# Mixer, first norm and latent attention: value units before query units, and a new order of levels, attention, taps and state products

## What was changed

The convolution units of the values (V0, V1) are loaded, projected and passed through taps before those of the queries (Q0, Q1). On TensorE the levels, the attention of groups 1 to 3, the turns of the values, the query products and their sums stand in a new order, and `values_out` uses one bank for both halves of the tokens. ScalarE does its exponentials, scalings, copies, taps and splits in another order; VectorE does the value rows between levels and the splits of Q0+3 and Q1+3 behind the last level. In the first norm ScalarE squares both rows of tokens and VectorE scales the first; the second row is scaled in halves by both. In latent attention the first half of the score products of group 2 stands ahead, by pairs of heads, and the output of a group stands before the scores or the down projection that it followed. The functions values, keys, queries and decayed are defined earlier, with `values` reading `DT[1]` where it read `ps[tb]`. No other work is added or left out.

```diff
--- before.py
+++ after.py
@@ -139,7 +139,7 @@
                 unit(cols(w_in, 0, HD, 0), cols(w_in, 2 * HD, HD, HD), cols(w_in, HD, HD, 2 * HD), cols(w_in, 3 * HD, HD, 3 * HD))
-                for c0 in (1280, 1536, 2304, 2560, 3072):
+                for c0 in (2304, 2560, 1280, 1536, 3072):
                     unit(cols(w_in, c0))
...
@@ -398,21 +398,24 @@
             gain_act(act)
-            act.wait_ge(n_rstd, 1)
-            nc.scalar.mul(XN[:, 0, :], X[:, 0, :], stat[:, 6:7]).then_inc(n_xa, 1)
+            act.wait_ge(x_in[1], 16)
+            nc.scalar.activation(act_tmp[:, 2:4, :].rearrange("p a b -> p (a b)"), X[:, 1, :], ACT.Square, scale=D ** -0.5,
+                                 accum_out=stat[:, 2:3]).then_inc(n_sv, 1)
             half_split_hi(act, 0, 0)
+            act.wait_ge(n_rstd, 2)
+            nc.scalar.mul(XN[:, 1, 0:512], X[:, 1, 0:512], stat[:, 7:8]).then_inc(n_xa, 1)
+            norm_hi(act, 0, gain, range(0, 4))
             half_split_hi(act, 0, 1)
-            norm_hi(act, 0, gain)
+            norm_hi(act, 0, gain, range(4, KT))
             half_split_hi(act, 1, 0)
...
-            dve.wait_ge(x_in[1], 16)
-            nc.vector.scalar_tensor_tensor(act_tmp[:, 2:4, :].rearrange("p a b -> p (a b)"), X[:, 1, :], 1.0 / D, X[:, 1, :],
-                                           ALU.mult, ALU.mult, accum_out=stat[:, 2:3]).then_inc(n_sv, 1)
+            dve.wait_ge(n_rstd, 1)
+            nc.vector.tensor_scalar(XN[:, 0, :], X[:, 0, :], stat[:, 6:7], None, ALU.mult).then_inc(n_xv, 1)
             dve.wait_ge(n_rstd, 2)
-            nc.vector.tensor_scalar(XN[:, 1, :], X[:, 1, :], stat[:, 7:8], None, ALU.mult).then_inc(n_xv, 1)
+            nc.vector.tensor_scalar(XN[:, 1, 512:D], X[:, 1, 512:D], stat[:, 7:8], None, ALU.mult).then_inc(n_xv, 1)
             half_split_lo(dve, 0, 0)
...
@@ -477,12 +480,12 @@
-        def norm_hi(act, n, gain):
+        def norm_hi(act, n, gain, tiles=range(KT)):
             if n == 0:
...
                 act.wait_ge(par_ok, 2)
-            for t in range(KT):
+            for t in tiles:
                 if t < 4 or n in UNSCALED:
...
@@ -550,7 +553,9 @@
             for tb in range(TB):
-                pe.wait_ge(n_xv if tb else n_xa, 1)
+                pe.wait_ge(n_xv, tb + 1)
+                if tb:
+                    pe.wait_ge(n_xa, 1)
                 for t in (0, 4, 1, 5, 2, 6, 3, 7):
...
@@ -1449,6 +1454,15 @@
+        def at_part(gr, heads, m):
+            for h in heads:
+                b = h // 4 if gr.tb == 0 else h // 2
+                h0 = heads_of(gr, b)[0]
+                mm = nc.tensor.matmul(score_bank(gr, b)[:, (h - h0) * gr.n:(h - h0 + 1) * gr.n], gr.q(h)[m], gr.k(h)[m],
+                                      start=m == 0 and h == h0, stop=m == 1, skip_group_check=True)
+            return mm
         def at_turn(pe, gr):
...
@@ -1704,12 +1718,15 @@
             at_out(pe, gs[0])
+            pe.wait_ge(m_qn, 3)
+            at_part(gs[2], (0, 1), 0)
             at_turn(pe, gs[1])
             pe.wait_ge(m_qn, 4)
+            at_part(gs[2], (2, 3), 0)
             pe.wait_ge(m_rq, 4)
-            at_scores(pe, gs[2])
+            at_part(gs[2], range(NH), 1).then_inc(a_s, 1)
+            at_out(pe, gs[1])
             at_scores(pe, gs[3])
-            at_out(pe, gs[1])
...
@@ -1721,11 +1738,11 @@
             at_turn(pe, gs[3])
+            down_tb(u0 + 10, acts[1], 1, True)
+            at_out(pe, gs[3])
             pe.wait_ge(lo_ready, u0 + 12)
...
             down_tb(u0 + 11, acts[2], 0, False)
-            at_out(pe, gs[3])
-            down_tb(u0 + 10, acts[1], 1, True)
             pe.wait_ge(a_ol, a0 + 4)
...
@@ -1776,13 +1793,13 @@
             at_exp(act, gs[1])
+            at_scale(act, gs[1])
             queries(3)
-            at_scale(act, gs[1])
+            at_copy(act, gs[1])
             at_hi(act, gs[0])
             split_hi(act, u0 + 10)
-            at_copy(act, gs[1])
+            at_hi(act, gs[1])
             at_exp(act, gs[2])
-            at_hi(act, gs[1])
             at_scale(act, gs[2])
...
@@ -2023,10 +2040,10 @@
         LAST = LEVELS
-        QB, K0, K1, ZB, KB, VB, KAVA, QA, Q0, Q1, V0, V1, Z1, O0 = range(14)
-        CONVS = ((K0, ps[1], kT, 0, 4), (K1, ps[0], kT, 2, 6), (Q0, ps[1], qT, 0, 0), (Q1, ps[0], qT, 2, 2),
-                 (V0, ps[1], vT, 0, 8), (V1, ps[0], vT, 2, 10))
+        QB, K0, K1, ZB, KB, VB, KAVA, QA, V0, V1, Q0, Q1, Z1, O0 = range(14)
+        CONVS = ((K0, ps[1], kT, 0, 4), (K1, ps[0], kT, 2, 6), (V0, ps[1], vT, 0, 8), (V1, ps[0], vT, 2, 10),
+                 (Q0, ps[1], qT, 0, 0), (Q1, ps[0], qT, 2, 2))
         KEYS = (ps[4], ps[5])
...
@@ -2039,7 +2056,7 @@
             pool.dma_start(dnr[:], I["dn_norm"][0].partition_broadcast(P)).then_inc(d_in, 16)
-            pool.wait_ge(landed[KB % RAW], landed_at[KB])
+            pool.wait_ge(landed[VB % RAW], landed_at[VB])
             pool.wait_ge(n_tr, n_tr_count[n] + 4)
...
@@ -2089,8 +2106,8 @@
             up_by_tile(pe, ps[0], u0 + QB, ready)
+            start_pe(pe)
             up_by_tile(pe, ps[1], u0 + K0, None)
-            start_pe(pe)
             unit_in(K1)
...
@@ -2190,52 +2207,58 @@
+            def values_out(tb):
+                pe.wait_ge(d_si, 3)
+                if tb:
+                    pe.wait_ge(d_vt, tb)
+                rows_out(DT[1], vT, tb, d_vr)
             for tb in range(TB):
...
             pe.wait_ge(e_p, 5)
-            feature_half(Q0, ps[1], 0)
+            feature_half(V0, ps[1], 0)
             level_front(1)
...
             at_scores(pe, gs[1])
+            feature_half(V0, ps[1], 1)
+            level_back(1)
+            feature_half(V1, ps[0], 0)
+            level_front(2)
+            feature_half(V1, ps[0], 1)
+            level_back(2)
+            at_turn(pe, gs[1])
+            pe.wait_ge(d_c, 18)
+            feature_half(Q0, ps[1], 0)
+            level_front(3)
+            at_out(pe, gs[1])
             feature_half(Q0, ps[1], 1)
-            level_back(1)
+            level_back(3)
+            pe.wait_ge(a_ol, gs[1].g + 1)
+            at_scores(pe, gs[2])
+            values_out(0)
+            level_front(4)
+            pe.wait_ge(d_c, 24)
             feature_half(Q1, ps[0], 0)
-            level_front(2)
-            at_turn(pe, gs[1])
+            level_back(4)
             feature_half(Q1, ps[0], 1)
-            at_out(pe, gs[1])
-            level_back(2)
-            pe.wait_ge(d_c, 18)
-            feature_half(V0, ps[1], 0)
-            at_scores(pe, gs[2])
-            level_front(3)
-            feature_half(V0, ps[1], 1)
-            level_back(3)
             at_turn(pe, gs[2])
-            pe.wait_ge(d_c, 24)
-            feature_half(V1, ps[0], 0)
-            level_front(4)
-            pe.wait_ge(a_ol, gs[1].g + 1)
+            level_front(5)
+            values_out(1)
             at_out(pe, gs[2])
-            feature_half(V1, ps[0], 1)
-            level_back(4)
+            level_back(5)
             pe.wait_ge(a_ol, gs[2].g + 1)
             at_scores(pe, gs[3])
+            last_front()
             pe.wait_ge(d_c, 30)
             token_half(Z1, ps[1], 0)
-            level_front(5)
+            last_back()
             token_half(Z1, ps[1], 1)
-            pe.wait_ge(d_c, 36)
-            pe.wait_ge(d_si, 4)
-            rows_out(ps[0], vT, 0, d_vr)
-            level_back(5)
-            pe.wait_ge(e_p, 7)
-            rows_out(ps[1], vT, 1, d_vr)
-            at_turn(pe, gs[3])
             def query_keys(tb):
-                pe.wait_ge(v_dc, LAST)
+                pe.wait_ge(d_si, 4)
+                if tb:
+                    pe.wait_ge(u_c, 3)
                 for h, g, hs in heads(tb):
...
@@ -2246,21 +2269,15 @@
-            last_front()
-            for tb in range(TB):
-                query_keys(tb)
-            last_back()
-            pe.wait_ge(d_si, 5)
-            pe.wait_ge(a_pt, gs[3].nb0 + gs[3].tb + 1)
-            query_sums(0)
-            query_sums(1).then_inc(d_qk, 1)
             pe.wait_ge(v_u, 2 * LAST + 2)
...
             pe.wait_ge(d_kt, TB + 1)
-            products(ps[1], kbg, Em, 1, u_p)
+            products(DT[1], kbg, Em, 1, u_p)
+            at_turn(pe, gs[3])
+            query_keys(0)
...
@@ -2305,13 +2322,18 @@
             turn(DT[0], At, 0, d_at)
+            query_keys(1)
+            pe.wait_ge(d_si, 5)
+            query_sums(0)
+            query_sums(1).then_inc(d_qk, 1)
+            pe.wait_ge(c_s, 1)
+            state_w()
             pe.wait_ge(d_qa, 2)
             turn(DT[1], At, 1, d_at)
-            pe.wait_ge(u_c, 3)
-            pe.wait_ge(c_s, 1)
-            state_w()
             pe.wait_ge(d_qd, 1)
+            pe.wait_ge(e_p, 7)
             state_out()
+            pe.wait_ge(d_c, 36)
             inside(0)
...
@@ -2321,16 +2343,18 @@
             inside(1)
-            early_parts(4)
+            early_parts(6)
             pe.wait_ge(f_o, 2)
```

(166 more changed lines are left out.)

## The program it belongs to

```python
def hybrid_token_mixer(h, w_in, swa_sinks, dn_conv_w, dn_a_log, dn_dt_bias, dn_norm, w_out, slopes_swa, slopes_moba):
    proj = h @ w_in
    qa, ka, va, qb, kb, vb, qkv_c, z_c, b_c, a_c = jnp.split(proj, split_at, axis=-1)
    o_a = swa_sink_attention(qa, ka, va, swa_sinks, slopes_swa)
    o_b = moba_attention(qb, kb, vb, slopes_moba)
    qkv_c = jax.nn.silu(causal_depthwise_conv(qkv_c, dn_conv_w))
    qc, kc, vc = jnp.split(qkv_c, 3, axis=-1)
    qc, kc = l2_norm(qc), l2_norm(kc)
    beta = jax.nn.sigmoid(b_c)
    g = -jnp.exp(dn_a_log) * jax.nn.softplus(a_c + dn_dt_bias)
    o_c = gated_delta_rule(qc, kc, vc, g, beta)
    o_c = rms_norm(o_c, dn_norm) * jax.nn.silu(z_c)
    return jnp.concatenate([o_a, o_b, o_c], axis=-1) @ w_out

def gated_delta_rule(q, k, v, g, beta):
    ...
    L = jnp.where(strict, jnp.einsum('bhnid,bhnjd->bhnij', k_beta, k) * decay, 0.0)
    rhs = jnp.concatenate([v * beta[..., None], k_beta * jnp.exp(g)[..., None]], axis=-1)
    sol = lax.linalg.triangular_solve(L + jnp.eye(C), rhs, left_side=True, lower=True, unit_diagonal=True)
    u, w = sol[..., :dv], sol[..., dv:]
    a_intra = jnp.einsum('bhnid,bhnjd->bhnij', q, k) * decay
    ...
    def step(state, xs):
        v_new = u_c - jnp.einsum('bhcd,bhde->bhce', w_c, state)
        o = jnp.einsum('bhcd,bhde->bhce', qd_c, state) + jnp.einsum('bhij,bhje->bhie', a_c, v_new)
        state = state * jnp.exp(gl_c)[..., None, None] + jnp.einsum('bhcd,bhce->bhde', kd_c, v_new)
        return state, o

def chunk_causal_mla_attention(q_nope, q_pe, k_nope, k_pe, v):
    def one_block(args):
        s = (jnp.einsum('bqhd,bkhd->bhqk', qn_b, k_nope) + jnp.einsum('bqhd,bkd->bhqk', qp_b, k_pe)) * scale
        s = jnp.where(chunk_mask(q_idx, k_idx)[None, None], s, jnp.finfo(jnp.float32).min)
        return jnp.einsum('bhqk,bkhd->bqhd', jax.nn.softmax(s, axis=-1), v)
    ...
```

## The kernel as it stood

| what | before |
|---|---|
| time, median of 3 runs | 956.54 us (956.24 to 958.02) |
| the profiled execution: its time, its span | 956.23 us, 954.3 us |
| TensorE busy (share of the span) | 932.3 us (98%) |
| TensorE weight loads | 822.7 us (86%) |
| VectorE busy | 665.5 us (70%) |
| ScalarE busy | 512.3 us (54%) |
| split_lo of a unit (L237), VectorE | 146 times, 2265 ns each |
| split_hi of a unit (L223), ScalarE | 147 times, 1896 ns each |
| HBM, over the span | 171 GB/s |

### Profiler output for the unedited kernel

The page is one execution under the profiler, slowest core; times in us unless marked ns, Lnnn a source line. Parts: engine busy times, 40 slices in busy tenths (PEclk is TensorE's granted clock), DMA queues, the critical chain, the costliest instruction groups (busy, mean ns, idle before and its releaser), DMA issues.

```text
span 954.3 us, 14790 instructions
## 1 busy us (share of the span) xinstructions
PE 932.3 (98%) x5853; PEld 822.7 (86%) x5853; DVE 665.5 (70%) x857; ACT 512.3 (54%) x692; POOL 30.6 (3%) x48
## 2 busy tenths in 40 slices
PE   8999999999999999999999999999999999999997
PEld 8998887988888878899988888888998788888885
DVE  5766856798988887676668665657767585655664
ACT  5864764756666566443346444445747564444443
POOL 2100001100000000000000000001000000000000
PEclk9999999999999999999999999999999999999999
DMA  9942224655656546555546555655453455656531
GB/s 299 265 134 94 89 68 152 224 177 178 218 177 219 177 133 204 194 177 177 166 143 216 196 177 189 204 181 178 117 157 133 133 193 190 202 188 191 204 132 45
DMA packets 118399, 164.26 MB, mean 172 GB/s; under 512 B 14510, under 2 KB 96875, under 8 KB 118219
## 3 DMA queue, kind: packets, MB, share of 16 engines
q1 hardware_dynamic: 116731, 158.52, 51.2%
q0 software_dynamic: 1312, 4.68, 1.7%
q10 hardware_dynamic: 304, 0.33, 0.1%
HBM read 162.47 MB, written 1.05 MB: 171 GB/s over the span
## 4 chain that ended last, share of the span: by engine, by line
PE 93%; ACT 3%; DVE 2%; issue 1%; DMA 0%; POOL 0%; POOLq 0%; DVEq 0%; ACTq 0%
PE ps L281 19%; PE ps L283 19%; PE ps L282 19%; PE ps L992 19%; PE ps L989 9%; PE ps L1449 1%; PE ps L1470 1%; PE ps L1333 1%; PE ps L543 1%; ACT act_tmp L2363 1%; PE ps L1459 1%; DVE w_lo L237 0%; ACT act_tmp L1499 0%; DMA X<-in_x_dram 0%; PE ps L2083 0%
## 5 line engine op out<-in xcount | busy, mean ns | idle before, releaser
L237 DVE TENSOR_TENSOR w_lo<-raw,w_hi 128x2048 fp32r<-128x2048 f32 (+1 forms) x146 | 330.4, 2265 | 120.5 <-ACT w_hi L223 120.3
L223 ACT ACTIVATE w_hi<-raw 128x2048 fp32r<-128x2048 f32 x147 | 278.6, 1896 | 103.4 <-PE ps L283 100.1
L992 PE MATMUL ps<-hT,w_hi 128*128 128x512 f32 x768 | 241.2, 395 | 0.0
L989 PEld LDWEIGHTS ps<-hT,w_lo 128*128 128x128 f32 x768 | 144.0, 188 | 33.5
L281 PE MATMUL ps<-w_hi,act_hi 128*128 128x512 f32 x416 | 162.9, 391 | 0.0
L283 PE MATMUL ps<-w_lo,act_hi 128*128 128x512 f32 x416 | 162.0, 389 | 0.0
L282 PE MATMUL ps<-w_hi,act_lo 128*128 128x512 f32 x416 | 161.9, 389 | 0.0
L989 PE MATMUL ps<-hT,w_lo 128*128 128x256 f32 x768 | 151.1, 278 | 0.0
L281 PE MATMUL ps<-hT,w_hi 128*128 128x256 f32 x424 | 122.3, 288 | 1.4 <-DVE hT L502 0.9
L282 PE MATMUL ps<-hT,w_lo 128*128 128x256 f32 x424 | 119.9, 283 | 0.0
L283 PE MATMUL ps<-hT,w_hi 128*128 128x256 f32 x424 | 119.8, 283 | 0.0
(11 more groups left out here) (336 smaller groups left out, 1017.3 us busy)
## 6 DMA issues: line engine op xcount, KB each, us to landing
raw<-in_mlp_w_dram SPq DMA_DIRECT2D x64, 1024.0 KB, 5.2
raw<-in_w_up_dram SPq DMA_DIRECT2D x22, 1024.0 KB, 5.0
raw<-in_a_w_in_dram SPq DMA_DIRECT2D x16, 1024.0 KB, 5.3
raw<-in_w_in_dram SPq DMA_DIRECT2D x11, 1024.0 KB, 7.1
raw<-in_w_down_dram SPq DMA_DIRECT2D x11, 1024.0 KB, 4.9
raw<-in_a_w_out_dram SPq DMA_DIRECT2D x8, 1024.0 KB, 4.8
raw<-in_w_out_dram SPq DMA_DIRECT2D x4, 1024.0 KB, 5.0
raw<-in_b_w_o_dram SPq DMA_DIRECT2D x4, 1024.0 KB, 4.9
```

The lines of the kernel that those rows point to most:

```text
L223: nc.scalar.activation(w_hi[:, s, 0:n], raw[:, r, 0:n], ACT.Copy).then_inc(hi_ready, 1)
L237: nc.vector.tensor_tensor(w_lo[:, s, 0:n], raw[:, r, 0:n], w_hi[:, s, 0:n].bitcast(F32), ALU.subtract).then_inc(lo_ready, 1)
L989: nc.tensor.matmul(banks[:, b + t, S:2 * S], w_l[:, k, t * P:(t + 1) * P], hT[:, k, 0, :], start=k == 0, stop=False, skip_group_check=True)
L992: mm = nc.tensor.matmul(banks[:, b + t, :], w_h[:, k, t * P:(t + 1) * P], hT[:, k, :, :].rearrange("p x s -> p (x s)"), start=False, stop= ...
```

## Forecast, written ahead of the run

The prediction took TensorE, busy 98% of the span, as the bound. Gains of 3.8 (mixer), 0.4 (first norm) and 2.6 (latent attention) sum to 6.8 us off 956.5; with 0.5 us kept back this gives 950.2 us, range 947.6 to 954.2.

## On the chip

The edit saved 1.0% of the run time.

The changed kernel takes 946.83 us (median of 4 runs, 946.76 to 947.98) against 956.67 us of the kernel before beside it (median of 4, 956.24 to 958.02): a ratio of 0.9898, with a 95% interval of 0.988 to 0.9915. The profiled execution took 946.77 us, its span is 944.8 us.

What follows compares the result with a forecast made beforehand.

Steps and rivals of the forecast that it cites:

- 3.7 us are three waits of the turns for ScalarE's scaling, and the new order fills them: Mixer's second half: 3.7 us of TensorE's idle time are three waits before turns; products and half a projection unit fill them.
- the mixer's term: Mixer's second half: of 4.6 us that TensorE idles in three stretches of 10 us, 3.8 us come back.
- The term for latent attention: Latent attention: TensorE idles 3.45 us in 40; moving group 2's output and half a down projection returns 2.6 us.
- The term for the first norm: Kernel start: TensorE first waits for XN, which takes ScalarE 1147 ns to write and VectorE 753 ns; 0.4 us back.
- The reserve of 0.5 us: Whole kernel: 0.5 us kept off the gains for waits that only show once the others are gone.
- The clause on ScalarE's crowded end: Mixer: query products, sums and the zs Silu leave the crowded end of ScalarE's chain, within the 3.8 us expected back.
- The feared stall of 6 to 8 us: Mixer's tail: VectorE's two late weight splits and delayed query sums stall it, giving about 958.5 us; chance of slower 0.05.

## Looking back

### Why the prediction was right in direction and short in size

**What gave the time.** TensorE has the same 932 us of work in both kernels, and the kernel is bound by it, so every stall taken away counted in full. Of 9.5 us of span, 5.06 came in the mixer between the first turn of level 1 and the next norm, 3.72 in latent attention and 0.79 ahead of level 1, of which 0.6 are the first norm's and 0.2 the mixer's. With latent attention alone put back the kernel took 950.61 us (3.8 more), with the first norm alone put back 947.42 us (0.6 more), and with the mixer put back its stretch was 89.41 us again instead of 84.29.

**The main cause: TensorE no longer stands before turns of probabilities and other small steps; in the mixer its own new order did that.** A turn of probabilities needs scores, VectorE's maximum, ScalarE's exponentials, VectorE's reciprocal and ScalarE's scaling, and TensorE needs work of its own for that time. The change puts more of it between. From the first score product to the turn of groups 1, 2 and 3 TensorE took 11.5, 7.6 and 12.5 us before, waits of 1.9, 0.9 and 1.0 us included, and takes 13.2, 9.3 and 13.3 us now, without a wait. From the first score product to the end of the scaling the old kernel took 11.4, 7.5 and 12.4 us and the changed one takes 11.6, 8.8 and 11.8. So the new orders of ScalarE and VectorE brought the scaling nearer in group 3 alone, by 0.6 us. Timeline of its scores, scaling and turn, before and then after:

```profile
110.41 1.99 PE L1449 MATMUL ps<-union 128*128 128x256 f32 x8
...
122.90 1.09 PE L1459 MATMUL ps<-ident,act_tmp 128*128 128x128 f32 x8 [0.95 <-ACT act_tmp L2363]
```

```profile
108.80 1.99 PE L1454 MATMUL ps<-union 128*128 128x256 f32 x8
...
118.90 1.70 ACT L2387 ACTIVATE act_tmp<-act_tmp,a_mx 128x256 f32<-128x256 f32 x4
...
122.06 1.04 PE L1473 MATMUL ps<-ident,act_tmp 128*128 128x128 f32 x8
```

With the turn of group 1 put ahead of 24 products and half a level, TensorE stalled 2.0 us in front of it and the mixer stretch grew by 2.10 us. With the turn of group 2 one half unit earlier it grew by 2.48 us, with that of group 3 ahead of the products of the inverse by 1.32 us. ScalarE's and VectorE's orders were the new ones in all three, so they are not enough without TensorE's. The first move made alone in the old kernel took the stall away: TensorE reached its next wait 1.75 us sooner, and five of seven executions lay about 1.8 us below the fastest ones of the old kernel. The profiled one kept only 0.3 us of it, as TensorE's granted clock fell for 3.5 us behind the next waits. So the step "3.7 us are three waits of the turns for ScalarE's scaling, and the new order fills them" was right. Whether TensorE's new order would give all of it beside the old orders of ScalarE and VectorE was not run.

**The step that failed: the mixer's term, 3.8 us forecast, 5.06 measured.** The sum took idle time from three stretches of 10 us, 4.6 us, and left out 0.77 us from 90 to 100 us and 0.30 us in two others: 5.7 us from 80 to 140 us in all. Then it kept 0.8 us as staying behind, about what did stay (1.0 us). And the idle column is itself short: a product's end is modelled, and stalls put back one by one showed 2.02, 2.44 and 1.09 us of idle and cost 2.10, 2.48 and 1.32 us. Over the mixer the idle column fell by 4.7 us and the stretch by 5.06. So of the 1.3 us that the term lacks, 1.1 are the idle time left out and 0.4 the modelled ends, less 0.2 that stayed beyond the 0.8.

**The term for latent attention failed as well: 2.6 us forecast, 3.72 measured.** The forecast saw the waits of 1.4, 1.4 and 0.6 us, which went, and came back when this part was undone. It then took back 2.6 of 3.45 us idle without naming a wait that would stay. Only 0.15 us stayed, and the idle column understated this part too, by 0.4 us. Its two reasons, the output of the second group ahead of the last scores and half a down projection ahead of the third group's use, bear on the two waits before down projections. The old kernel's wait of 1.4 us at 741.9 us is the clearest: TensorE waited for the output of the second group to pass through ScalarE and VectorE, and that output now starts 28.7 us behind the rotary product instead of 33.4. For the wait of 1.4 us before the turn of the second group the forecast gave no reason, and there another engine has a share: counted from that rotary product, at 705.12 us before and 699.32 us after, ScalarE's scaling ended at 27.2 us before and ends at 26.4 us now, since it stands ahead of ScalarE's work on the queries, and the first four early score products fill 0.6 us. Timeline rows of that scaling, before and then after:

```profile
730.59 1.70 ACT L2363 ACTIVATE act_tmp<-act_tmp,a_mx 128x256 f32<-128x256 f32 x4
```

```profile
724.00 1.71 ACT L2387 ACTIVATE act_tmp<-act_tmp,a_mx 128x256 f32<-128x256 f32 x4 [0.29 <-DVE a_mx L2381]
```

These shares are read from the traces; this part was put back only as a whole.

**The term for the first norm, 0.4 us forecast, 0.6 measured, for a reason half missed.** The forecast priced ScalarE's 1147 ns against VectorE's 753 ns. The other half is GpSimd: its power of a 128x1 column took 1.42 us while VectorE squared the second row of tokens, and 0.57 us when ScalarE did the squaring instead. The first transpose came 1.2 us earlier than with this part put back, of which about half was lost again before the mixer's levels.

**The reserve of 0.5 us** for waits that appear once others are gone was not needed as a deduction: new waits of 0.7 and 0.3 us are already within the 5.06 us. Of the 3.4 us by which the forecast was too slow, 1.3 are the mixer's term, 1.1 that of latent attention, 0.5 this reserve and 0.4 the stretch ahead of level 1; each of the four was too cautious.

**The clause on ScalarE's crowded end was wrong in part.** It said that moving the query products, their sums and the gate's Silu out of the crowded end of ScalarE's work was part of the gain. With the squares of the queries, the copy of z and the gate's Silu moved ahead of ScalarE's copies again in the changed kernel, the mixer stretch grew by 0.10 us: it held nothing there. In the old kernel one piece of it did, as a turn of rows at 121.3 us waited 0.64 us for the copy of z. What does matter in the changed kernel is which table ScalarE has loaded: with the queries' Silu ahead of the exponentials one more load of 1.28 us was needed later, and the kernel took 948.43 us, 1.6 us more, by way of the gate, VectorE and the row turn at 144 us. The query products and sums were not moved back by themselves.

**The feared stall of 6 to 8 us** by two late weight splits on VectorE did not come: the splits ran from 118.0 to 122.5 us, and VectorE then still waited 1.5 us for the query products. TensorE shows no wait from there to the turn of rows at 142.2 us, and there one of 0.3 us.

**What stays open.** The three turns moved one by one cost 5.9 us together, more than the mixer's gain; the places tried for groups 2 and 3 are not those of the old kernel, so these costs do not say how the gain splits. Nor was it measured apart what came from the turns and what from the old waits of 0.8 us for VectorE's level 3, 0.6 us before the turn of rows and 0.2 us before the query products. The order of values before queries was not tried alone.

### What to carry to other kernels

When one engine is busy 98% of the span, list its waits and ask for each whether work that is ready can stand in front of it. Where the new order does fill a wait, count it in full, and add something for the modelled ends, rather than rounding down at each step. Price the distance between a producer and its consumer on the bound engine first. The order on the other engines comes second, and is not nothing: here, by the traces, an earlier scaling took 0.8 us from a wait in latent attention, and a table load that one move added cost 1.6 us by way of an engine that works in order.

### What the runs showed of the hardware

**GpSimd slows beside a VectorE instruction with two inputs in SBUF, the on-chip memory.** In the first norm the same power of a 128x1 column took 0.57 us with VectorE idle and 1.42 us beside VectorE's squaring of 1.23 us. In the changed mixer GpSimd's power of a 128x4 column took 1.04 us the first time, with VectorE idle, and 2.99 us the second, beside a weight split of 2.28 us. The chain of work that ended last passes through both (its rows give 1.05 and 3.00 us):

```profile
134.34 1.05 POOL dd L2071
...
137.71 3.00 POOL dd L2071
```

The Trainium skill, GPSIMD Engine Reference, section 1 (Specifications), states that GpSimd's SBUF interfaces are shared with VectorE, with contention for VectorE instructions that have two SBUF inputs. Both cases here are of that kind, and the traces agree.

**TensorE's clock rose at different moments in executions of nearly the same start.** Each execution issues 18 warm products behind the transpose of the gain. Timeline of the changed kernel, and then of the one with the turn of group 1 put back, whose start is the same code:

```profile
5.06 0.24 PE L358 MATMUL ps<-ident,act_f 8*128 8x8 f32 x1 [0.22 <-DMA act_f<-in_mix_pre_norm_dram]
5.23 2.83 PE L372 MATMUL ps<-ident 128*128 128x128 f32 x18
```

```profile
5.36 0.24 PE L358 MATMUL ps<-ident,act_f 8*128 8x8 f32 x1 [0.52 <-DMA act_f<-in_mix_pre_norm_dram]
5.53 4.21 PE L372 MATMUL ps<-ident 128*128 128x128 f32 x18
```

In the first, the products start every 213 ns until 6.3 us and every 111 ns from there; in the second, every 213 ns until 10.2 us, and the transposes of the norm wait for them, so that the first projection starts 1.4 us later. The profile's column of the granted clock shows 1.00 in all of them, so the clock is read here from the starts: their ratio is nearly that of the two levels, 1.2 and 2.4 GHz, and where the column does show 0.50, around 103 us of another run, products of 256 columns start every 213 ns instead of every 119. What decides the moment is open. The wait for the DMA of the gain had been 0.52 us instead of 0.22, but in three other executions with waits of 0.46, 0.58 and 0.76 us the products started every 111 ns from 5.7 us or sooner, and in a fourth, with 0.58 us, only from 10.2 us. The Trainium skill, TensorE: Matmul & The Clock Gate, section "What's actually happening", states that the lower clock is the default, that activity releases it, and that the moment varies by about half a microsecond either way from run to run. The starts agree that it varies, but here by far more, from 5.4 to 10.2 us.

**The clock can also fall behind short waits.** In the profiled execution of the old kernel with the turn of group 1 moved, TensorE waited 0.79 and 0.90 us, close together, and the granted clock was 0.65 and then 0.50 for about 3.5 us, which cost 1.5 us. The kernel before has the same two waits and kept 1.00 in its profile. The late rise and this fall, worth 1.4 and 1.5 us, fit the levels on which single times of the old kernel fall; that they make these levels was not measured.

**A change of ScalarE's table took 1.28 us each time**, and the next activation started 0.02 us behind it. The Trainium skill, ScalarE activation tables: per-element evaluation and per-set limits, section "What a function is on this engine", gives 1283 ns between functions of different sets; the trace agrees.
